# Modulation sums in units of four row tiles by 512 columns, summed over partitions by narrow matmuls

### What is the reference?

```python
def adaln(cond, w, b):
    m = jax.nn.silu(cond) @ w + b
    return m.reshape(cond.shape[0], 1, N_MOD, D_MODEL)

def ffn_half(x, m, j, g, wg, wu, wd):
    return x + 0.5 * m[:, :, j + 2] * swiglu(modulate(x, g, m[:, :, j], m[:, :, j + 1]), wg, wu, wd)
...
for l in range(DEPTH):
    mp = adaln(c_ctx[None], mod_w[l], mod_b[l])
    ms = adaln(c, mod_w[l], mod_b[l])
```

### Which lines change?

A modulation unit of 8 row tiles by 256 columns becomes half of a unit of 4 row tiles by 512 columns: the two units of a pair are now the upper and lower half of the rows of the same 512 columns, added into one `macc`. TensorE turns once per pair, with eight matmuls whose stationary operand is a block of `macc` and whose moving operand is two columns of ones (each 1/1024), instead of eight transposes in two groups. VectorE then scales by 1024 and adds the bias in one operation, without a reduction. The turn stands later in the pair: between the two up tiles, or after the first of the last two output tiles. The plan of which parts carry units moves: part 1 carries 4 units instead of 8 in `ffn0` and none instead of 8 in `ffn1`, and `ffn2` carries 16 instead of 4.

```diff
-MOD_PLAN = {0: (12, 8, 10, 0), 1: (12, 8, 10, 0), 2: (4, 0, 0, 0), 3: (0, 0, 0, 0)}
+MOD_PLAN = {0: (12, 4, 10, 0), 1: (12, 0, 10, 0), 2: (12, 4, 0, 0), 3: (0, 0, 0, 0)}
+MOD_K, MOD_C = DT // 2, 2 * PAIR
...
-        def mod_src_run(layer, first, step):
-            return mod_w[:, :, layer, bass.ds(first * PAIR + step, PAIR)]
+        def mod_src_run(layer, first, step, s):
+            return mod_w[:, s * MOD_K:(s + 1) * MOD_K, layer, bass.ds(first * PAIR + step, MOD_C)]
...
-        def mod_sum(q0, i=0):
-            slot = q0 % 2
-            dve.wait_ge(mturn_ok, (i * 2) + (q0 - 1))
-            dve.wait_ge(mod_in[slot], (i * 16) + ((q0 - MOD_HEAD) // 2 * 16 + 16))
-            for k in range(DT):
+        def mod_sum(q0, i, s):
+            dve.wait_ge((mturn_ok, macc_ok)[s], (i * 2) + (q0 + s))
+            dve.wait_ge(mod_in[s], (i * 16) + ((q0 - MOD_HEAD) // 2 * 16 + 16))
+            for k in range(MOD_K):
                 for c in range(2):
-                    if k == 0:
-                        st.mark(nc.vector.tensor_scalar(macc[:, slot, c], mraw[:, slot, k], cs[:, k, c:c + 1], None, ALU.mult))
+                    scalar = cs[:, s * MOD_K + k, c:c + 1]
+                    if s == 0 and k == 0:
+                        st.mark(nc.vector.tensor_scalar(macc[:, c], mraw[:, s, k], scalar, None, ALU.mult))
                         continue
-                    st.wait(back=1)
-                    ins = nc.vector.scalar_tensor_tensor(out=macc[:, slot, c], in0=mraw[:, slot, k],
-                                                         scalar=cs[:, k, c:c + 1], in1=macc[:, slot, c],
+                    if k:
+                        st.wait(back=1)
+                    ins = nc.vector.scalar_tensor_tensor(out=macc[:, c], in0=mraw[:, s, k], scalar=scalar, in1=macc[:, c],
                                                          op0=ALU.mult, op1=ALU.add)
...
         def mod_reduce(q0, i=0):
-            dve.wait_ge(mturn_ok, (i * 2) + (q0 + 1))
-            st.link(nc.vector.tensor_reduce(mred[:], psA[:, :].rearrange("p (c t b) -> p c t b", c=2, b=P), AX.X, ALU.add))
-            col = bass.ds(i * 4 + 2 * q0, 2)
-            nc.vector.tensor_tensor(mod[:, :, col], mred[:],
-                                    modb[:, col].rearrange("p (o t) -> p o t", o=1).to_broadcast([P, 2, 2]),
-                                    ALU.add).then_inc(mred_ok, 1)
+            dve.wait_ge(mturn_ok, (i * 2) + (q0 + 2))
+            col = bass.ds(i * 4 + 2 * q0, 4)
+            nc.vector.scalar_tensor_tensor(out=mod[:, :, col], in0=psA[:, 0:16].rearrange("p (c t o) -> p c t o", c=2, o=2)[:, :, :, 0],
+                                           scalar=float(D), in1=modb[:, col].rearrange("p (o t) -> p o t", o=1).to_broadcast([P, 2, 4]),
+                                           op0=ALU.mult, op1=ALU.add).then_inc(mred_ok, 2)
...
                             if carries:
-                                mod_sum(q0, i)
-                                mod_reduce(q0, i)
-                                mod_sum(q0 + 1, i)
+                                mod_sum(q0, i, 0)
+                                mod_sum(q0, i, 1)
...
         def mod_turn(q0, i=0):
-            pe.wait_ge(macc_ok, (i * 2) + (q0 + 1))
+            pe.wait_ge(macc_ok, (i * 2) + (q0 + 2))
             pe.wait_ge(mred_ok, (i * 2) + q0)
-            for n in range(4):
-                ins = turn(psA[:, n * P:(n + 1) * P], macc[:, q0 % 2, n // 2, n % 2 * P:(n % 2 + 1) * P])
-            ins.then_inc(mturn_ok, 1)
+            for n in range(8):
+                ins = nc.tensor.matmul(psA[:, 2 * n:2 * n + 2], macc[:, n // 4, n % 4 * P:(n % 4 + 1) * P], ones[:, 0:2],
+                                       start=True, stop=True)
+            ins.then_inc(mturn_ok, 2)
...
-                            if carries:
-                                mod_turn(q0, i)
                             slot = unit_in(base, 1, i)
                             passed(pe, prod_ok, t)
                             unit_tile(slot, 0, DT, hh, hl, 0, runs_of(psU, 0), True, True).then_inc(up_mm, 1)
+                            if carries:
+                                mod_turn(q0, i)
                             unit_tile(slot, 1, DT, hh, hl, 0, runs_of(psU, 1), True, True).then_inc(up_mm, 1)
-                            if carries:
-                                mod_turn(q0 + 1, i)
...
-                                if carries:
-                                    mod_turn(q0 + s, i)
+                                    if carries and s == 1 and m == 0:
+                                        mod_turn(q0, i)
```

More of the change, by code:

```diff
@@ L158, in build @@
     wl, _ = sb("wl", [P, 2, UNIT], F32R)
-    mraw, at_m = sb("mraw", [P, 2, DT, PAIR])
-    macc, _ = sb("macc", [P, 2, 2, PAIR])
+    mraw, at_m = sb("mraw", [P, 2, MOD_K, MOD_C])
+    macc, _ = sb("macc", [P, 2, MOD_C])
     end_m = top[0]
@@ L254, in build @@
             n_res += 4
-    PER_MOD = 32
+    PER_MOD = 2 * (2 * MOD_K - 1)
     n_mixer_stores = 4 * ("even" in phases) + 2 * ("odd" in phases)
@@ L1713, in load @@
                                 layer = 0 if q0 + 2 * lo < 36 else 1
-                                load_mod(i * 2 + q, q % 2, mod_src_run(layer, q - 36 * layer, i * 2 * PAIR))
+                                load_mod(i * 2 + q, q % 2, mod_src_run(layer, q0 - 36 * layer, i * MOD_C, s))
                     turns(sp, lo, hi, load, apart=base == 0 and lo == 0)
@@ L1901, in _ @@
         st = Steps(dve, dve_steps)
-        def mod_sum(q0, i=0):
-            slot = q0 % 2
-            dve.wait_ge(mturn_ok, (i * 2) + (q0 - 1))
-            dve.wait_ge(mod_in[slot], (i * 16) + ((q0 - MOD_HEAD) // 2 * 16 + 16))
-            for k in range(DT):
+        def mod_sum(q0, i, s):
+            dve.wait_ge((mturn_ok, macc_ok)[s], (i * 2) + (q0 + s))
+            dve.wait_ge(mod_in[s], (i * 16) + ((q0 - MOD_HEAD) // 2 * 16 + 16))
+            for k in range(MOD_K):
                 for c in range(2):
-                    if k == 0:
-                        st.mark(nc.vector.tensor_scalar(macc[:, slot, c], mraw[:, slot, k], cs[:, k, c:c + 1], None, ALU.mult))
+                    scalar = cs[:, s * MOD_K + k, c:c + 1]
+                    if s == 0 and k == 0:
+                        st.mark(nc.vector.tensor_scalar(macc[:, c], mraw[:, s, k], scalar, None, ALU.mult))
                         continue
-                    st.wait(back=1)
-                    ins = nc.vector.scalar_tensor_tensor(out=macc[:, slot, c], in0=mraw[:, slot, k],
-                                                         scalar=cs[:, k, c:c + 1], in1=macc[:, slot, c],
+                    if k:
+                        st.wait(back=1)
+                    ins = nc.vector.scalar_tensor_tensor(out=macc[:, c], in0=mraw[:, s, k], scalar=scalar, in1=macc[:, c],
                                                          op0=ALU.mult, op1=ALU.add)
-                    if k == DT - 1 and c == 1:
+                    if k == MOD_K - 1 and c == 1:
                         ins.then_inc(macc_ok, 1)
@@ L2019, in turn @@
                             if carries:
-                                mod_reduce(q0 + 1, i)
+                                mod_reduce(q0, i)
                         else:
                             if carries:
-                                mod_sum(q0, i)
-                                mod_reduce(q0, i)
-                                mod_sum(q0 + 1, i)
+                                mod_sum(q0, i, 0)
+                                mod_sum(q0, i, 1)
                             for m in range(2):
```

### Where does the old version spend its time?

One profiled execution on the slowest core, in us unless ns is written; L12 is line 12 of the kernel. 1 busy time (PEld: TensorE's weight loads), 2 busy tenths in 40 slices (PEclk: granted clock), 3 DMA queues, 4 the chain that ended last, 5 costly groups with the idle time before them and its releaser, 6 DMA issues.

```text
span 3113.0 us, 46259 instructions
## 1 busy us (share of the span) xinstructions
PE 2812.0 (90%) x18077; PEld 2647.8 (85%) x18077; DVE 1513.1 (49%) x2514; ACT 892.6 (29%) x1198; POOL 1081.7 (35%) x328
## 2 busy tenths in 40 slices
PE   6998999798798779989997999998998787999998
PEld 2998999797575679989997999997887677999997
DVE  3888886425666468888856401004163334001004
ACT  3221122331245433311223231223233233331222
POOL 2443344342101133443343444444332023444342
PEclk8999999898898789999998999998998678999998
DMA  6344442221000024444423312212221001222211
GB/s 227 122 131 131 144 147 77 92 72 52 27 1 14 1 89 128 139 132 148 134 76 100 95 57 91 68 61 68 81 72 38 31 14 47 75 66 83 77 55 64
DMA packets 244932, 258.77 MB, mean 83 GB/s; under 512 B 4964, under 2 KB 240104, under 8 KB 244840
## 3 DMA queue, kind: packets, MB, share of 16 engines
q1 hardware_dynamic: 244168, 254.88, 25.5%
q10 hardware_dynamic: 672, 2.62, 0.2%
HBM read 253.66 MB, written 3.82 MB: 83 GB/s over the span
## 4 chain that ended last, share of the span: by engine, by line
PE 70%; DVE 13%; issue 11%; ACT 3%; POOL 1%; DVEq 1%; DMA 0%; SPq 0%; ACTq 0%; POOLq 0%
PE psU L2090 11%; PE psU L2094 11%; PE psU L2092 11%; PE psG L2090 8%; PE psG L2092 8%; PE psG L2094 8%; DVE macc L1914 3%; PE psB L989 2%; DVE nf L1945 1%; PE psU L1604 1%; DVE af L2017 1%; DVE ssum L1977 1%; PE psU L1600 1%; POOL hl L1755 1%; PE psA L2085 1%
## 5 line engine op out<-in xcount | busy, mean ns | idle before, releaser
L1750 POOL TENSOR_TENSOR wl<-raw,wh 128x2048 fp32r<-128x2048 f32 x185 | 862.8, 4664 | 1214.7 <-ACT wh L1796 1214.7
L1796 ACT CAST wh<-raw 128x2048 fp32r<-128x2048 f32 x185 | 352.8, 1907 | 953.5 <-PE psU L2094 659.2
L2090 PE MATMUL psG<-hh,wh 128*128 128x384 f32 x1776 | 421.0, 319 | 76.7 <-DVE hl L1952 37.0
L1914 DVE SCALAR_TENSOR_TENSOR macc<-mraw,cs,macc 128x256 f32<-128x256 f32 x896 | 436.5, 558 | 0.0
L2090 PE MATMUL psU<-hh,wh 128*128 128x384 f32 (+1 forms) x1792 | 412.7, 311 | 12.2 <-DVE hl L1952 6.4
L2092 PE MATMUL psG<-hl,wh 128*128 128x384 f32 x1776 | 413.3, 314 | 0.0
L2094 PE MATMUL psG<-hh,wl 128*128 128x384 f32 x1776 | 412.5, 314 | 0.0
L2092 PE MATMUL psU<-hl,wh 128*128 128x384 f32 (+1 forms) x1792 | 410.1, 310 | 0.0
L2094 PE MATMUL psU<-hh,wl 128*128 128x384 f32 (+1 forms) x1792 | 409.9, 310 | 0.0
L2017 DVE TENSOR_TENSOR af<-sg,psU 128x384 f32<-128x384 f32 (+1 forms) x176 | 73.9, 482 | 600.4 <-PE psU L2094 600.4
L2090 PEld LDWEIGHTS psG<-hh,wh 128*128 128x128 f32 x1776 | 277.7, 193 | 91.7 <-issue 86.0
(11 more groups left out here) (431 smaller groups left out, 3954.6 us busy)
## 6 DMA issues: line engine op xcount, KB each, us to landing
mraw<-in_mod_w SPq DMA_DIRECT2D x64, 1024.0 KB, 5.1
raw<-in_ffn_w_gate SPq DMA_DIRECT2D x44, 1024.0 KB, 5.6
raw<-in_ffn_w_up SPq DMA_DIRECT2D x44, 1024.0 KB, 5.4
raw<-in_ffn_w_down SPq DMA_DIRECT2D x32, 768.0 KB, 4.3
raw<-in_ffn_w_down SPq DMA_DIRECT2D x32, 640.0 KB, 4.0
raw<-in_odd_w_in SPq DMA_DIRECT2D x12, 1024.0 KB, 5.4
raw<-in_even_w_in SPq DMA_DIRECT2D x9, 1024.0 KB, 5.4
mshift<-in_mod_w SPq DMA_DIRECT2D x1, 4096.0 KB, 15.3
```

Source lines behind the costliest of these rows:

```text
L1750: nc.gpsimd.tensor_tensor(wl[:, slot], raw[:, slot], wh[:, slot].bitcast(F32), ALU.subtract).then_inc(w_lo, 1)
L1796: nc.scalar.copy(wh[:, slot], raw[:, slot]).then_inc(w_hi, 1)
L1914: ins = nc.vector.scalar_tensor_tensor(out=macc[:, slot, c], in0=mraw[:, slot, k], scalar=cs[:, k, c:c + 1], in1=macc[:, slot, c], op0=ALU ...
L2090: nc.tensor.matmul(ps, lhs_h, rhs_h[:, lo:hi], start=first, stop=False)
```

### How long did it take before?

| | before |
|---|---|
| time, median of 3 | 3116.14 us (3115.26 to 3117.13) |
| profiled execution's span | 3113.0 us |
| TensorE matmul busy | 2812.0 us (90%) |
| VectorE busy | 1513.1 us (49%) |
| ScalarE busy | 892.6 us (29%) |
| GpSimd busy | 1081.7 us (35%) |
| share of the chain that ended last: TensorE, VectorE, issue | 70%, 13%, 11% |

### Faster or slower?

Change in run time: +3.8%.

The changed kernel takes 3237.26 us (median of 4 runs, 3234.03 to 3239.28) against 3116.19 us before; the ratio is 1.0385, interval 1.037 to 1.040. It is 121 us slower.

A forecast was written before the change was run, and what follows sets the result against it. TensorE was taken to bound the kernel, waiting on VectorE's modulation sums. From 3116 us, 39 less, 6 and about 8 to 10 more gave 3092, taken as 3090 us; range 3065 to 3108.

The forecast's parts named there:

- the wait: TensorE's idle time for macc before the transposes, 39.3 us in 31 waits; forecast to go at upward turns.
- four turns of output pairs: Output pairs still carrying sums, turn at about 16 us: some stalls stay, put at 6 us.
- the price of the sums: VectorE's modulation sums: 16 steps of 512 columns, about 12 us for a pair instead of 18.
- a step of 512 columns: One VectorE summing step: about 0.74 us, where one of 256 columns took 0.56 us.
- the addition of the bias: VectorE's two additions of 2.1 us in a pair: with both reductions they shrink to one small operation.
- 512 narrow records: TensorE's 256 two-column fp32 matmuls, two records each: estimated 0.1 us each, 51 us, 10 us more than the transposes.
- The strongest way to be slower: Unhidden TensorE weight loads of 0.231 us for 512 records: 118 us, total about 3154 us; slower by over 0.2%: chance 0.09.

### Why was the prediction wrong?

**The main cause: the turn was put ahead of the end of the sums, and the sums are long because GpSimd holds VectorE.** The prediction was 3090 us, and the kernel took 3237.3 us. The prediction let VectorE's 16 summing steps of a pair of tiles take about 12 us, so that the sums end 14 to 19 us into the pair, and TensorE come to the turn at 21 us, so that the wait went away. TensorE did come at 21 us. But the steps took 21.6 us and ended 23.3 us into the pair. Unhindered they are at most 16 x 0.745 = 11.9 us, and VectorE made little headway through the 13.0 us in which GpSimd subtracted beside it: a step that started beside a subtraction of 4.63 us lasted 5.10 us in place of 0.745 us, which is called a hold below. TensorE stood 2.4 us at the turn of 23 gate and up pairs, where nothing was forecast, and 25.0 us at four turns of output pairs, where 6 us were: 80.4 us in all, where it had stood 39.3 us before. The proof is the place of the turn: with it behind the fourth tile of a pair instead of the third, and everything else as changed, the kernel took 3100.4 us against 3237.3 us, and the wait was 2.9 us. That it is GpSimd that holds VectorE was shown with the turn left where the change put it: with GpSimd's subtraction for a weight unit cut to half, the 16 steps took 15.1 us and the wait fell to 7.2 us.

**The step that failed is the price of the sums, 12 us for a pair: it left the holds by GpSimd out.** Its price of 0.74 us for a step of 512 columns came from another operation and is one without a hold, while the 0.56 us that it set against it for 256 columns is a mean with holds in it (0.472 us in the median). And it read the 2.1 us mean of the addition of the bias before the change as that operation's own cost, which would shrink with it. These are that addition in the timeline of the kernel before, in two pairs, and GpSimd's instruction beside the first:

```profile
150.16 4.11 DVE L1927 TENSOR_TENSOR mod<-mred,modb 128x4 f32 x1 [0.17 <-DVE mred L1925]
...
180.46 4.12 DVE L1927 TENSOR_TENSOR mod<-mred,modb 128x4 f32 x1 [0.17 <-DVE mred L1925]
```

```profile
149.64 4.61 POOL L1750 TENSOR_TENSOR wl<-raw,wh 128x2048 fp32r<-128x2048 f32 x1 [6.59 <-ACT wh L1796]
```

The addition has four numbers for each partition to add and takes 0.163 us at the shortest in that kernel's trace, and 1.076 us in the median. The 4.11 us began at 150.16, while GpSimd subtracted from 149.64 to 154.25; the next addition, from 165.91, took 1.07 us beside a subtraction of 1.57 us that began at 165.38. These were holds. A hold falls on whatever VectorE has at hand then; taking away the small operation handed it to a step of the sums. Before, the hold of 4.11 us came after the pair's first turn and ahead of a second sum that still ended at 160.33 us, before its turn at 163.18 us. After, both long holds stand in front of the only turn.

**The clock was left out.** The prediction priced a wait by its idle time alone. In the changed kernel 2.35 us of idle and 1.9 us of narrow records (each of the turn's eight matmuls of two columns leaves two) were followed by 3.5 us at a granted clock of 0.53, mostly the lower of its two levels, 1.2 GHz instead of 2.4 GHz. The *Trainium skill*, page "TensorE: Matmul & The Clock Gate", Part 1, has these two levels, with the lower as the state that idleness brings; the trace agrees, with 0.53 behind the wait and 1.00 at the same place without it. With one of the eight narrow matmuls left, the clock still fell behind 19 of 27 waits, so the narrow matmuls are not needed for it, though they seem to add to it. The 137 us between the changed kernel and the one with the late turn divide as follows: 77.5 us is the wait, 10.8 us the turn's own records (70.9 against 60.1 us busy), and 49 us remain. The share of the clock not granted in the 8 us behind each of the 32 turns adds up to 49.6 us in the changed kernel and 4.0 us with the late turn, so at most 46 us, nearly all that remains, are the lower clock. That share is worked out from the granted clock, not measured by a run of its own.

**What was right.** A step of 512 columns takes 0.745 us unhindered (0.74 forecast). There are 512 narrow records. Their cost was forecast at 10 us over the transposes; without the wait they are busy 60.1 us against 40.9 us, 19 us more. Had the wait gone, the kernel would have been faster, if by less than the 26 us forecast: with the late turn the wait is 36.4 us shorter than before and the records 19.2 us longer, 17 us less in all, and the kernel was 16.5 us faster than the one before (3100.4 against 3116.9 us). The strongest way to be slower that the prediction named, long weight loads, was not it (the loads took 0.192 us in the median, and without the wait the 512 records were busy 60.1 us, not 118 us): the longer wait, with the clock that it cost, was.

### What carries over to other kernels?

An operation whose mean is many times its shortest run (here 2.08 us against 0.163 us) may be mostly holding time that belongs to another engine; removing the operation can move the hold to its neighbour, so count the other engine's busy time in the stretch, not the instruction. When two engines pass work round a ring (sums, turn, last tile, product, sums), put each hand-over where its slowest contributor has surely finished, and add up the whole ring before moving one point of it. A wait on TensorE costs its idle time and, when it is long enough for the clock to fall, part of the work behind it too.

### What did the runs show of the hardware that was not expected?

A `scalar_tensor_tensor` with two SBUF inputs did not end before the GpSimd `tensor_tensor` beside it had ended: 5.10 us for a step beside a subtraction of 4.63 us, 0.745 us in the median. The small addition of the bias was held in the same way, from 0.163 us to over 4 us. A plain fp32 matmul of two columns left two records that cost 0.105 us each at full clock (1.68 us for 16 with the late turn), so eight of them took longer than eight fp32 transposes of 128 columns (0.65 us for four). Sixteen such narrow records in a row left the clock at 1.00 at all 30 turns where wide matmuls ran right up to them, while a wait of 2.4 us in front of them was followed by 0.50 to 0.63 each time; with two records instead of 16 behind a wait of about that length or more it fell in 19 cases of 27.
